# Heads two to eight of block 1 chosen between block 1's own u rows, not in the query stage

**Trace summary.** The page is one execution under the profiler, slowest core; times in us unless marked ns, Lnnn a source line. Parts: engine busy times, 40 slices in busy tenths (PEclk is TensorE's granted clock), DMA queues, the critical chain, the costliest instruction groups (busy, mean ns, idle before and its releaser), DMA issues.

```text
span 3669.9 us, 23325 instructions
## 1 busy us (share of the span) xinstructions
PE 2170.4 (59%) x8363; PEld 1372.9 (37%) x8363; DVE 2809.8 (77%) x3528; ACT 266.3 (7%) x597; POOL 972.2 (26%) x1032
## 2 busy tenths in 40 slices
PE   8989988999999688899000265500026550003565
PEld 8988855655555357765000022200012220001221
DVE  2711394678987858766999988899998889998776
ACT  2120101320020000010000000000000000000000
POOL 0000031011222323200333333333333334333332
PEclk9999999999999898999555577755557775556777
DMA  8887896558889999952799999999999999999998
GB/s 284 270 297 241 277 393 257 173 206 294 301 311 407 417 360 416 398 210 69 323 428 427 427 427 428 427 411 427 427 418 427 427 427 416 427 427 428 427 427 342
DMA packets 371602, 1314.54 MB, mean 358 GB/s; under 512 B 20208, under 2 KB 237600, under 8 KB 238624
## 3 DMA queue, kind: packets, MB, share of 16 engines
q0 software_dynamic: 147456, 1073.81, 70.3%
q1 hardware_dynamic: 224032, 239.25, 19.8%
HBM read 1308.79 MB, written 4.19 MB: 358 GB/s over the span
## 4 chain that ended last, share of the span: by engine, by line
PE 45%; DMA 36%; DVE 14%; issue 2%; POOL 1%; ACT 1%; another core or an unknown queue 1%; DVEq 0%; POOLq 0%; SPq 0%; ACTq 0%
PE PS L326 33%; DMA ring<-in_peer_u,idx 17%; DMA ring<-in_peer_v,idx 14%; DVE ring L690 8%; PE PS L543 6%; PE PS L465 4%; DVE PS L701 3%; DMA raw<-in_w_out 2%; DMA raw<-in_w_in 1%; POOL ring L1281 1%; DMA B<-in_x 1%; PE PS L309 1%; DMA raw<-in_peer_w_q 0%; PE PS L368 0%
## 5 line engine op out<-in xcount | busy, mean ns | idle before, releaser
L543 PE MATMUL PS<-ring,O 128*128 128x512 f32 x768 | 557.7, 893 | 1359.8 <-DMA ring<-in_peer_v,idx 1359.8
L690 DVE SCALAR_TENSOR_TENSOR ring<-ring,PS 128x2048 f32<-128x2048 f32 x512 | 1160.5, 2285 | 52.1 <-DMA ring<-in_peer_u,idx 32.7
L701 DVE SCALAR_TENSOR_TENSOR PS<-ring,hact,PS 128x2048 f32<-128x2048 f32 x412 | 970.2, 2355 | 200.6 <-DMA ring<-in_peer_v,idx 144.0
L1281 POOL DMA_INDIRECT ring<-in_peer_u,idx x512 | 491.8, 960 | 1746.1 <-DVE ring L690 1210.5
L543 PEld LDWEIGHTS PS<-ring,O 128*128 128x128 f32 x768 | 213.5, 292 | 1703.3 <-DMA ring<-in_peer_v,idx 1442.2
L1281 POOL DMA_INDIRECT ring<-in_peer_v,idx x512 | 479.4, 936 | 922.0 <-DVE PS L701 427.2
L326 PE MATMUL PS<-B,raw 128*128 128x384 f32 x1856 | 621.3, 494 | 38.1 <-DMA raw<-in_w_in 37.0
L326 PEld LDWEIGHTS PS<-B,raw 128*128 128x128 f32 x1856 | 353.9, 193 | 287.5 <-DMA raw<-in_w_in 39.7
L326 PE MATMUL PS<-ring,raw 128*128 128x128 f32 x2880 | 335.3, 279 | 11.6 <-DMA raw<-in_peer_w_q 5.2
L326 PEld LDWEIGHTS PS<-ring,raw 128*128 128x128 f32 x2880 | 331.5, 196 | 14.1 <-DMA raw<-in_peer_w_q 5.3
L465 PE MATMUL PS<-raw,A 128*128 128x256 f32 x768 | 179.4, 398 | 31.7 <-DMA raw<-in_w_out 20.1
(11 more groups left out here) (217 smaller groups left out, 1190.3 us busy)
## 6 DMA issues: line engine op xcount, KB each, us to landing
raw<-in_w_in SPq DMA_DIRECT2D x116, 1024.0 KB, 6.3
raw<-in_w_out SPq DMA_DIRECT2D x32, 1024.0 KB, 7.9
raw<-in_peer_w_q SPq DMA_DIRECT2D x32, 1024.0 KB, 5.5
raw<-in_w_attn_out SPq DMA_DIRECT2D x16, 1024.0 KB, 6.3
raw<-in_w_conv_out SPq DMA_DIRECT2D x16, 1024.0 KB, 7.9
ring<-in_peer_u,idx POOLq DMA_INDIRECT x512, 14.5
ring<-in_peer_v,idx POOLq DMA_INDIRECT x512, 12.4
A<-in_x SPq DMA_DIRECT2D x3, 1024.0 KB, 9.7
```

The costliest lines, as they stand in the source:

```text
L543: ins = pe.matmul(PS[:, b, :], diag[:, j % DG, :], ring[:, s, b * 512:(b + 1) * 512], start=j == 0, stop=j == HK // VP - 1)
L690: v.scalar_tensor_tensor(out=ring[:, s, :], in0=ring[:, s, :], scalar=1.0, in1=xy, op0=ALU.mult, op1=ALU.mult, accum_out=hid[:, n:n + 1]). ...
L701: v.scalar_tensor_tensor(out=xy, in0=ring[:, s, :], scalar=hact[:, n:n + 1], in1=xy, op0=ALU.mult, op1=ALU.add).then_inc(slot_used[s], 1)
L1281: pool.indirect_dma_start(ring[:, s, :], None, table[0], bass.IndirectOffsetOnAxis(idx[:, m, n:n + 1], 0)).then_inc(gathered[s], 16)
```

**Old kernel.**

| what | value |
|---|---|
| median of three runs | 3669.88 us (3669.75 to 3671.27) |
| the profiled execution | 3671.65 us, span 3669.9 us |
| VectorE busy, whole span | 2809.8 us (77%) |
| TensorE matmul busy, whole span | 2170.4 us (59%) |
| query stage, 1640 to 1680 us | TensorE busy 40.00 of 40 us, VectorE 27.18 |
| block 1's u rows, 1840 to 1960 us | VectorE busy 112.08 of 120 us, DMA share 1.01, 427 GB/s |
| stretches of 1800 to 3300 us, lowest DMA share | 0.99 |
| gathers of u rows, of v rows | 512, 14.5 us to landing; 512, 12.4 us |

**Task.**

```python
def peer_ffn(xn, w_q, sub_keys, u_tab, v_tab):            # xn: 512 x 2048
    q = (xn @ w_q).reshape(B, T, 8, 2, 128)               # query stage
    s = jnp.einsum("bthpd,hpnd->bthpn", q, sub_keys)      # scores, 128 keys in each half
    s1, i1 = lax.top_k(s[..., 0, :], 16)                  # "rank": best 16 of each half
    s2, i2 = lax.top_k(s[..., 1, :], 16)
    cand_s = s1[..., :, None] + s2[..., None, :]          # "choose": best 16 of 256 sums of a head
    cand_i = i1[..., :, None] * 128 + i2[..., None, :]
    top_s, pos = lax.top_k(cand_s.reshape(B, T, 8, 256), 16)
    idx = jnp.take_along_axis(cand_i.reshape(B, T, 8, 256), pos, axis=-1)
    gates = jax.nn.softmax(top_s, axis=-1)                # gate_shift, gexp, gate_norm
    # in blocks of 128 tokens, 8 heads x 16 = 128 experts for each token:
    hid = jnp.einsum("tkd,td->tk", u_tab[idx], xn)        # u rows
    act = jax.nn.gelu(hid) * gates
    return jnp.einsum("tk,tkd->td", act, v_tab[idx])      # v rows
```

**Patch.** Block 1's first head is still chosen in the query stage, after the first ranks. Its heads two to eight are chosen in the rows of block 1, each ahead of the 16 u rows of the head before it, as block 0's are. Their top sums get two buffers by turns, since block 0's may still be needed. The shift of block 1's gates moves with its last head. Block 1's rows still begin only when the query stage's ranks are all done.

```diff
--- before.py
+++ after.py
@@ -175,7 +175,7 @@
         pick = sb("pick", [P, 2, TOPK, TOPK])
         cand = sb("cand", [P, TOPK, TOPK])
         cand2 = sb("cand2", [P, TOPK * TOPK])
-        tops = sb("tops", [P, PH, TOPK])
+        tops = sb("tops", [P, 2, PH, TOPK])
         sumv = sb("sumv", [P, TOPK])
         sumi = sb("sumi", [P, TOPK], U32)
         sump = sb("sump", [P, 2, TOPK], U32)
@@ -646,7 +646,7 @@
                 heads.did(v.max(sumv[:, 8:16], cand2[:, :]))
                 heads.wait()
                 heads.did(v.max_index(sumi[:, 8:16], sumv[:, 8:16], cand2[:, :]))
-                heads.did(v.tensor_copy(tops[:, h, :], sumv[:, :]))
+                heads.did(v.tensor_copy(tops[:, m % 2, h, :], sumv[:, :]))
                 heads.wait()
                 heads.did(v.tensor_scalar(sump[:, 0, :], sumi[:, :], 4, None, ALU.logical_shift_right))
                 heads.did(v.tensor_scalar(sump[:, 1, :], sumi[:, :], TOPK - 1, None, ALU.bitwise_and))
@@ -665,18 +665,19 @@
                 v.wait_ge(idx_ready, PH * m + h + 1)
 
             def gate_shift(m):
-                gate_steps.did(v.tensor_copy(rs[:, 0, :], tops[:, :, 0]))
+                top = tops[:, m % 2, :, :]
+                gate_steps.did(v.tensor_copy(rs[:, 0, :], top[:, :, 0]))
                 gate_steps.wait()
-                v.tensor_tensor(tops[:, :, :], tops[:, :, :], rs[:, 0, :].unsqueeze(2).to_broadcast([P, PH, TOPK]),
-                                ALU.subtract).then_inc(sub_ready, 1)
+                v.tensor_tensor(top, top, rs[:, 0, :].unsqueeze(2).to_broadcast([P, PH, TOPK]), ALU.subtract)\
+                 .then_inc(sub_ready, 1)
 
             def gate_norm(m):
                 v.wait_ge(gexp_done, m + 1)
-                gate_steps.did(v.tensor_reduce(rs[:, 0, :], tops[:, :, :], AX.X, ALU.add))
+                gate_steps.did(v.tensor_reduce(rs[:, 0, :], tops[:, m % 2, :, :], AX.X, ALU.add))
                 gate_steps.wait()
                 gate_steps.did(v.reciprocal(rs[:, 1, :], rs[:, 0, :]))
                 gate_steps.wait()
-                v.tensor_tensor(gates[:, :].rearrange("p (h k) -> p h k", h=PH), tops[:, :, :],
+                v.tensor_tensor(gates[:, :].rearrange("p (h k) -> p h k", h=PH), tops[:, m % 2, :, :],
                                 rs[:, 1, :].unsqueeze(2).to_broadcast([P, PH, TOPK]), ALU.mult).then_inc(gate_step, 1)
                 gate_steps.n += 1
 
@@ -716,8 +717,8 @@
                                            op0=ALU.mult, op1=ALU.mult).then_inc(out_ready, 1)
 
             BLOCKED = -1.0
-            chosen = 0
-            passed = -1
+            dense_done = False
+            heads_of_0 = 0
             ended = -1
             here = ("q",)
 
@@ -726,9 +727,9 @@
 
             def block_rows(m):
 
-                nonlocal passed, ended
+                nonlocal heads_of_0, ended
                 g, bi = of_block(m)
-                while m == 1 and chosen < 1:
+                while m == 1 and not dense_done:
                     yield BLOCKED
                 if m == 0:
                     for b in range(4, 8):
@@ -743,14 +744,14 @@
                 v.wait_ge(xn_ready, m + 1)
                 yield 2.4
                 for h in range(PH):
-                    if m == 0 and h + 1 < PH:
-                        choose(0, h + 1)
+                    if m <= 1 and h + 1 < PH:
+                        choose(m, h + 1)
+                        heads_of_0 += 1
                         if h + 1 == PH - 1:
-                            gate_shift(0)
-                            aside("gexp", 0)
+                            gate_shift(m)
+                            if m == 0:
+                                aside("gexp", 0)
                         yield 8.9
-                    while m == 1 and chosen < h + 1:
-                        yield BLOCKED
                     for n in range(TOPK * h, TOPK * (h + 1)):
                         u_row(m, n)
                         if m > 1 and h == 0 and n in (3, 6, 9):
@@ -759,15 +760,12 @@
                 for n in range(HK - RING, HK):
                     s, before = row_slot(m, 0, n)
                     v.wait_ge(slot_used[s], before + 1)
-                while m == 1 and chosen < PH + 1:
-                    yield BLOCKED
                 gate_norm(m)
                 aside("gelu", m)
                 yield 0.6
                 v.wait_ge(gelu_done, m + 1)
                 v.tensor_tensor(hact[:, :], hact[:, :], gates[:, :], ALU.mult).then_inc(hact_ready, 1)
                 v.wait_ge(hact_ready, m + 1)
-                passed = m
                 yield 0.3
                 last = None
                 for n in range(HK):
@@ -945,7 +943,7 @@
                         v.sem_inc(mix_done, 1)
 
             def dense(g):
-                nonlocal here, taps, clock, chosen
+                nonlocal here, taps, clock, dense_done
                 here = ("q",)
                 us, fast = g.unit_us, g.t / 960 + 0.16
                 glu_ok = [False] * 4
@@ -1034,14 +1032,11 @@
                     for b in range(2):
                         rank(g, 2 * it + b, 2 + b)
                     dense_op(t, 12 * g.nb * 0.29 + 1.4)
-                    if g.n:
-                        while passed < 0:
+                    if it == 0:
+                        while g.n and heads_of_0 < PH - 1:
                             step_rows()
-                        choose(1, it)
-                        chosen = it + 1
-                        dense_op(t, 8.9)
-                    elif it == 0:
-                        choose(0, 0)
+                        choose(g.n, 0)
+                dense_done = g.n == 1
                 v.sem_inc(ranked, 1)
 
             def all_rows():
@@ -1055,8 +1050,6 @@
             here = ("end",)
             while ended < 0:
                 step_rows()
-            gate_shift(1)
-            chosen = PH + 1
             for part in range(3):
                 for _ in range(3):
                     step_rows()
@@ -1098,7 +1091,7 @@
 
             def gexp(m):
                 act.wait_ge(sub_ready, m + 1)
-                act.activation(tops[:, :, :], tops[:, :, :], ACT.Exp).then_inc(gexp_done, 1)
+                act.activation(tops[:, m % 2, :, :], tops[:, m % 2, :, :], ACT.Exp).then_inc(gexp_done, 1)
 
             def gelu(m):
                 act.wait_ge(gate_step, 4 * m + 4)
```

**After the run.** Run time stayed within half a per cent, up by 0.2%.

The kernel takes 3678.28 us with the change (median of 15 runs, 3675.26 to 3681.24) against 3669.88 (median of 15): ratio 1.002, 95% interval 1.0013 to 1.0027, so it is slower by 5 to 10 us. The profiled execution took 3680.62 us, with a span of 3678.8 against 3669.9 in that of before. One run of before took 4720.53 us, more than 1000 us over all the others, and is left out of the ratio.

What follows compares the result with a forecast made beforehand. VectorE, at 41.1 us a head against 39.25 for gathers, was taken to bind block 1's u rows; a slot free at 2008.9 against 1998.5 put the gathers 10 us later: 3680 us, range 3675.5 to 3684.5.

Steps and rivals of the forecast that it cites:

- The gain: End of the query stage: without the choices behind the last scores, block 1's input comes some 9 us earlier, about 1748.3.
- The first u row does not get all of that gain: Start of block 1's u rows: the first choice, 5.8 us, comes ahead of row 0, which starts at 1756.5.
- VectorE binds the u rows: Block 1's u rows: a head takes VectorE 41.1 us against 39.25 for its gathers; DMA engines idle 1.9 us a head.
- The loss is not given back: After the u rows' choices: what the DMA engines lose, 1.9 us a head, stays lost, as they are full to the end.
- The sum: Gathers of block 1's u rows: 1998.5 before against a slot free at 2008.9 after, so 10 us later; kernel 3680 us.
- The last head or two run as before: End of block 1's u rows: the last one or two heads are bound by the gathers, as before the change.
- The way to the other side: Block 1's u rows: seven slots absorb the choices, gathers stay full, 3667 us; a result within 0.2% was given 15%.

**Why the prediction was right, and where 2 us of it went.**

**The main cause: seven choices of 5.8 us stand where VectorE had only 3.9 us a head to spare, and the gathers, which bind the kernel from there to its end, ran below their full rate for it.** With the change block 1's u rows took 328.7 us from the block's input to its gates instead of 311.4. With the seven choices left out they took 311.9. That is 17 us lost, against 9.4 us won by an earlier start, 7.9 in all at the end of the u rows; the medians are 8.4 us apart.

- *The gain: the input of block 1's u rows made 9 us earlier.* Right. In the query stage TensorE is busy without a gap, so choices there cost nothing except behind the last scores. From the start of the last scores to the input it took 19.6 us before and 10.2 after, and still 10.2 with five of the seven choices put back into the query stage. With all seven made in both places it took 19.3 again, and the kernel 3686.57 us, 8.3 above the change alone for a start 9.0 later: the start does count.
- *The first u row does not get all of that gain.* Right. It was forecast at 1756.5 and came at 1756.27, where it was at 1759.85 before, since a choice now stands between the input and the first row. The first slot is freed 3.6 us earlier, not 9.4.
- *VectorE binds the u rows: 41.1 us a head against 39.25 for 16 gathers.* Right. Heads took 41.12 us, and VectorE never waited for a gather, where it had waited 70 times before. The gathers fell from 428 to 408 GB/s. Over three heads they moved 50.50 MB against 52.73 in the same 123.4 us before, which is 1.7 us of full rate a head where 1.9 were forecast. Cutting each choice into six pieces of at most 1.4 us changed nothing (3677.0 us, u rows 329.0), so it is the sum of VectorE's work that counts, not the pause.
- *The loss is not given back, as the DMA engines are full to the end.* Right for the most part. They are at 427 GB/s again from 2040 us on, which was their rate before too. In the profiled executions 8.0 us of transfers were missing at 2040 us; the inputs of blocks 2 and 3 stood 7.1 and 6.5 us later, so some 1.5 us did come back at the starts of those blocks. The last final norm stood 9.0 later. Of the 2.5 us between, 1.3 are the last block of TensorE work, 6.50 us after and 5.23 before; the rest stays open.
- *The sum: the gathers 10 us later, the kernel 3680 us.* The delay of the gathers was 8.0 us, so two of the 10 were too many, and single parts missed by more. The forecast compared the end of the first 96 gathers that block 1's u rows free slots for, in the kernel before (1998.5, with 1 us for the ramp, the time until the queue runs full), with the moment in the kernel after at which the next slot is freed (2008.9). In the kernel before the 96th gather was issued at 1990.4 and landed 14.6 us later, at 2005.0: 6.5 us past the forecast. Block 0's output, a store of 1.05 MB through the same DMA engines, was not in the sum and is worth 2.5 us at the full rate; the first gather landed only 5.4 us after its issue at 1762.4, 2.4 us later than the sum had it; about 1.6 us stay open. In the kernel after, the slot was freed at 2008.0, since block 0's final norm and the gate shift took 2.8 us and not 3.5; but the gather issued there found an empty queue and landed at 2013.9, where the same one had landed at 2007.5 before. That is 6.4 us later, and until the engines were full again another 1.6 were lost, which gives the 8.0. That the total came out within 2 us is in part luck.
- *"The last head or two run as before, bound by the gathers."* Wrong. After the last choice VectorE ran its 32 rows in 70.7 us (2005.79 to 2076.5) without a wait, 2.21 us each. So it bound the u rows to their end. It hardly changes the total, as the gathers ran at full rate from 2040 us on.
- *The way to the other side, that the seven slots absorb the choices (3667 us).* It did not happen with seven choices, but it does with two. With only the last two heads chosen between the u rows the kernel took 3661.83 us, the u rows 311.9, and the gathers stayed at 427 GB/s through both pauses. By the landing times what decides is how much is queued when a choice begins. The first of those two met a full queue: a gather took 15.1 us to land before the first choice and 9.6 behind it, 13.1 before the second and 7.2 behind it, against 5.4 with nothing ahead. So each choice took 5.5 to 5.9 us out of the queue, the 16 rows between gave 3.5 back, and 1.8 us were left. With seven choices the queue never filled: around the last of them a gather took 10.7 us and then 5.5. By these figures a third choice behind the two would have met about 10.7 us and left the queue empty; that is an estimate, as no run had three to six choices there.

VectorE's time in the u rows of the changed kernel adds up from its trace alone: 128 x 2.209 + 7 x 5.78 + 2.4 (input) + 2.3 (block 0's final norm) + 0.5 (gate shift) = 328.4, measured 328.7. The Trainium skill, page "VectorE: DVE Perf Modes", section "The TRN2 errata — SBUF-src ops pay a fixed extra latency per instruction", gives (N + 151) / 0.96 ns for a float32 addition of two tensors, with 691 ns measured for 512 elements; for 256 it comes to 424, an estimate by that formula. The trace agrees: the two steps of a choice that combine two tensors of 512 elements take 0.69 us each, the sum over 256 takes 0.42.

The full rate of the gathers is 427 to 428 GB/s here. The Trainium skill, page "DMA: Bandwidth & Descriptors", section "Where 436 GB/s comes from", puts the ceiling of the 16 ports at 435.2; the trace agrees, 2% below it.

**What to carry to other kernels.**

Where one engine feeds on transfers that bind, its spare time in each round is (transfer time - its own time). Small work is free there only up to the sum of that, plus once what is queued ahead, here about 9 us of transfers; cutting the work finely did not help. Work that hides under a busy TensorE costs only its tail: move out just the pieces that stand behind the last result of that stage, and leave the rest where they are free; here moving two of the seven choices won 8 to 9 us where moving all seven lost 8. Of a busy share near 1.0 look at the bytes a second too: 1.01 and 0.99 to 1.00 look alike, 428 and 408 GB/s do not.

**What the runs showed of the hardware that was not expected.**

- A gather of 1.05 MB landed 5.3 to 5.5 us after its issue when nothing was ahead of it, and after 14.6 us (median, kernel before) with one issued every 2.45 us, so with about six on their way. So a full ring holds about 9 us of work that is queued and not yet moved, and a pause of 5.8 us in its consumer then leaves the rate at 427 GB/s, as the kernel with two choices among the u rows showed. With the change, the median landing fell to 9.6 us: a queue that lands sooner was here the sign of DMA engines that run short of work.
- The stages ahead of block 1 are alike in instructions on TensorE in the profiled executions of all six kernels (before, the change, and the four variants of it), but the last scores began anywhere from 1732.87 to 1738.55 us. That spread of 5.7 us is as large as what is measured here, so stretches were compared from an event inside each trace and not by absolute time.
